# The branch gates of a mixer computed in twelve pairs of seven products, and convolution taps moved to the input projection

## The diff under test

- The 24 gate tiles are taken in twelve pairs. A pair computes two output tiles with seven products, each of four matmuls of 128 x 256, from block matrices and their sums. VectorE makes the sums of the weights (four blocks of sums for each pair) and, once, those of the inputs, in `SQ`; ScalarE copies between banks; the gates go to four buffers `GS` after the sigmoid.
- Each pair is followed by its two projection tiles (4 matmuls of 128 x 512 each), which now go to the auxiliary banks.
- The first product of the first pair stands in the last part of attention, ahead of the last head's transposes.
- 90 of the 124 taps are placed in the input projection and around its norms; five go with each of the pairs 0 to 6 (34 in all).
- The layer norm of the convolution has its first sum after the gates of pair 7, with the two projections of pair 7 before the sum of squares. `qrms`, `kvrms` and `convln` keep their squares elsewhere, since `SQ` holds the sums.
- Slabs: two of gate blocks and one of projection blocks for each pair; 36 in all, as before.

```diff
-          ("branch", 36, 48), ...
+          ("branch", 36, 0), ...
...
 # TensorE
-            def branch(i):
-                for m in range(C8):
-                    t = T0["branch"] + 2 * m
-                    tile(t, Xr, i, 16, 12)
-                    tile(t + 1, [one(ZB[:, bass.ds(i * 4 + k, 1), :]) for k in range(4)], i, 16, 12)
...
-            loop(2, 32, 12, branch)
-            stats("convln", [(merged, 1)], lambda: tile(gate(0), Xr))
...
-            for m in range(2, C8):
-                tile(gate(m), Xr)
-                tile(proj(m), [ZB[:, 8 + k] for k in range(4)])
+            attention("att", latent_values, pool_mixes, lambda: begin_gates(0, None, True))
+            def projection(n):
+                t = proj_tile(n)
+                a_read(pe, t - 4)
+                for k in range(4):
+                    if n == 16:
+                        pe.wait_ge(ln_done, norm_done("convln", k))
+                    mm = pe.matmul(abank(t)[:, :], weights(1), ZB[:, 4 * (n // 8) + k], start=(k == 0), stop=(k == 3))
+                    signal(mm, a_full if k == 3 else None)
...
+            for p in range(12):
+                pair_of_gates(p, None, p == 0, p == 0)
+                st["n"] += 2
+                if p == 7:
+                    stats("convln", [(merged, 1)], lambda: projections(7))
+                else:
+                    projections(p)
             pe.wait_ge(merged, 2)
...
 # one pair of tiles (as in the later stages; begin() is its first product)
+                    product(e, lambda k: total(1, k), lambda k: TS[:, 0, k], True)
+                    pe.wait_ge(st_copy, st_at("copy", stage, p, 1, i))
+                    product(b, lambda k: total(2, k), lambda k: TS[:, 1, k], False)
+                    product(a, lambda k: pair_block(slab, 1, k), lambda k: XE[:, k, 1, 0:H], False)
+                    pe.wait_ge(st_copy, st_at("copy", stage, p, 3, i))
+                    product(c, lambda k: total(0, k), lambda k: TS[:, 2, k], False, 1)
+                    pe.wait_ge(st_sum, st_at("sum", stage, p, 1, i))
+                    product(b, lambda k: total(3, k), lambda k: XE[:, k, 1, H:S], False)
+                    pe.wait_ge(st_sum, st_at("sum", stage, p, 2, i))
+                    product(c, lambda k: pair_block(slab, 3, k), lambda k: TS[:, 3, k], False)
...
 # ScalarE
+            for p in range(12):
+                if p == 8:
+                    squares("convln")
+                    normalise("convln", lambda: copies("gates", 8))
+                else:
+                    copies("gates", p)
+                gate_outputs(p)
...
 # VectorE
+            sums_of_inputs("gates", "ln_in")
...
             for k in range(4):
...
+                if k:
+                    conv_taps((0, 0, 16, 32)[k], (0, 16, 32, 80)[k])
...
             norm_dve("qrms")
+            conv_taps(80, 90)
             norm_dve("kvrms")
...
+            sums_of_weights("gates", 0)
+            for p in range(12):
+                if p and p != 8:
+                    merge(2 * p - 2)
+                    merge(2 * p - 1)
+                if p < 7:
+                    conv_taps(90 + 5 * p, min(93 + 5 * p, 4 * TAPS))
+                third_sum("gates", p)
+                fourth_output("gates", p, GS[:, 2 * (p % 2) + 1, H:S])
+                if p < 7:
+                    conv_taps(min(93 + 5 * p, 4 * TAPS), min(95 + 5 * p, 4 * TAPS))
+                if p == 6:
                     sync()
+                    dve.engine_nop().then_inc(merged, 1)
+                if p < 11:
+                    sums_of_weights("gates", p + 1)
+                if p == 7:
+                    norm_dve("convln", lambda: (merge(14), merge(15)))
+            merge(22)
+            merge(23)
```

More of the change, by code:

```diff
@@ L310, in build @@
             for kind, per, each in (("prod", 7, 2), ("copy", 3, 0), ("sum", 2, 0), ("out", 3, 2), ("weights", 1, 0)):
-                so_far[kind] += per * (22 - plain) + each * plain
+                so_far[kind] += per * (PAIRS[stage] - plain) + each * plain
             so_far["inputs"] += 4
-        AFTER = {"s_in": "sout", "up0": "down0", "up1": "down1"}
+        AFTER = {"gates": "wout", "s_in": "sout", "up0": "down0", "up1": "down1"}
         def st_bank(stage, n):
@@ L428, in build, with proj_tile @@
         LN = {"ln_in": dict(index=0, src=X), "ln2": dict(index=1, src=R)}
[L430 to L434, removed]
+        def proj_tile(n):
+            return A0["proj"] + n if n < 14 else A0["convln"] + n - 13 if n < 16 else A0["proj2"] + n - 16
         block = ctx.enter_context(nc.Block())
@@ L601, in stats @@
                     mm.then_inc(a_full, 1)
-                    t += 1
+                    t += 3
                     if between:
@@ L820, in _, with products_of, shared_banks, eight_products @@
-            gate, proj = conv_gate_tile, conv_proj_tile
-            stats("convln", [(merged, 1)], lambda: tile(gate(0), Xr))
-            tile(gate(1), Xr)
-            tile(proj(0), [ZB[:, 8 + k] for k in range(4)], norm="convln")
-            tile(proj(1), [ZB[:, 8 + k] for k in range(4)])
-            for m in range(2, C8):
-                tile(gate(m), Xr)
-                tile(proj(m), [ZB[:, 8 + k] for k in range(4)])
+            def products_of(stage, norm, between=None):
+                n0, plain, t0 = SLAB0[STAGE_SLABS[stage][0]], PLAIN[stage], ST[stage]["inputs"]
+                assert st["b"] == 0
+                a, e, b, c = (st_bank(stage, n)[:, 0:H] for n in range(4))
+                def shared_banks():
+                    if plain:
+                        pe.wait_ge(st_out, st_at("out", stage, plain, 0))
+                    for out in (b, c):
+                        pe.matmul(out, ident, cstt[:, 0:H], start=True, stop=True)
+                def eight_products():
+                    for h in range(2):
+                        for n in range(4):
+                            slab = n0 + 2 * (n // 2)
+                            if h == 0:
+                                m_read(pe, T0[AFTER[stage]] + n - 4)
+                                if n % 2 == 0:
+                                    pe.wait_ge(slab_full[slab % NS], 16 * (slab // NS + 1))
+                                    pe.wait_ge(slab_full[(slab + 1) % NS], 16 * ((slab + 1) // NS + 1))
+                            for k in range(C8):
+                                if n == 0:
+                                    pe.wait_ge(*done(norm, h, k))
+                                q = ((2, 1), (0, 3))[n % 2][k % 2]
+                                mm = pe.matmul(st_bank(stage, n)[:, HALF[h]], pair_block(slab, q, k // 2),
+                                               X[:, k, HALF[h]], start=(k == 0), stop=(k == C8 - 1))
+                                if h == n == k == 0 or h == 1 and n == 2 and k < 2:
+                                    mm.then_inc(slab_used, 1)
+                                if h == 0 and (n, k) in between:
+                                    between[n, k]()
+                            if h:
+                                mm.then_inc(st_prod, 1)
+                def begin(p, i, first=False):
+                    slab = n0 + STAGE_SLABS[stage][1] * p
+                    if plain or not first:
+                        pe.wait_ge(st_out, st_at("out", stage, p, -1, i))
+                    else:
+                        for n in range(4):
+                            m_read(pe, T0[AFTER[stage]] + n - 4)
+                    for n in (slab, slab + 1):
+                        pe.wait_ge(slab_full[n % NS], lin(i, 16, 16 * (n // NS + 1)))
+                    product(a, lambda k: pair_block(slab, 2, k), lambda k: XE[:, k, 0, 0:H], True,
+                            2 if first and plain else 1, first and not plain, shared_banks if first else None)
+                def product(out, w, v, start, used=0, normed=False, between=None):
+                    for k in range(4):
+                        if normed:
+                            pe.wait_ge(*done(norm, 0, 2 * k))
+                        if between and k == 3:
+                            between()
+                        mm = pe.matmul(out, w(k), v(k), start=start and k == 0, stop=k == 3,
+                                       skip_group_check=not start)
+                        if k < used:
+                            mm.then_inc(slab_used, 1)
+                    mm.then_inc(st_prod, 1)
+                def pair(p, i, first=False, begun=False):
+                    slab = n0 + STAGE_SLABS[stage][1] * p
+                    def total(q, k):
+                        return SUMS[stage][p % 2][:, q, k * P:(k + 1) * P]
+                    if not begun:
+                        begin(p, i, first)
+                    pe.wait_ge(st_weights, st_at("weights", stage, p, 1, i))
+                    if first:
+                        pe.wait_ge(st_inputs, t0 + 1)
+                    product(e, lambda k: total(1, k), lambda k: TS[:, 0, k], True)
```

(167 more changed lines are left out.)

109 lines of the change are left out of this document (22 added, 87 removed).

## The computation

```python
# mixer_sublayer, h: (512, 1024); w_in holds, among others, the three gate matrices
gate[g] = sigmoid(h @ w_gate[g] + b_gate[g])            # g = pool, conv, attention; each (512, 1024)
u       = a * sigmoid(b)                                # (512, 512), two slices of h @ w_in
conv    = silu(layer_norm(causal_dwconv(u, conv_dw, 31 taps) + conv_b))
y       = gate[0] * (pool @ pool_proj) + gate[1] * (conv @ conv_proj) + gate[2] * (mla @ mla_proj)
return y @ w_out
```

## Baseline

| what | value |
|---|---|
| median of 3 runs | 2662.24 us (2659.21 to 2665.75) |
| the profiled execution's own time | 2655.42 us |
| its span | 2653.6 us |
| mean granted TensorE clock | 0.994 of full speed |
| busy over the span: TensorE / VectorE / ScalarE | 2580.8 us (97%) / 1170.4 us (44%) / 555.2 us (21%) |
| busy in 20.8 to 158 us (input projection): TensorE / VectorE | 136.48 / 35.66 us |
| busy in 252 to 430 us (most of the branches): TensorE / VectorE | 172.37 / 105.94 us |

### One profiled run, no edit

One profiled execution on the slowest core, in us unless ns is written; L12 is line 12 of the kernel. 1 busy time (PEld: TensorE's weight loads), 2 busy tenths in 40 slices (PEclk: granted clock), 3 DMA queues, 4 the chain that ended last, 5 costly groups with the idle time before them and its releaser, 6 DMA issues.

```text
span 2653.6 us, 28953 instructions
## 1 busy us (share of the span) xinstructions
PE 2580.8 (97%) x9684; PEld 1711.8 (65%) x9684; DVE 1170.4 (44%) x2144; ACT 555.2 (21%) x1203; POOL 82.0 (3%) x117
## 2 busy tenths in 40 slices
PE   7998999999999999999998999999999999999998
PEld 5445443485444447888745888856844558888667
DVE  4056663152111117646375766621420656666313
ACT  3134001030000003213232322210221433222102
POOL 0001000000000001000020000000000100000000
PEclk9999999999999999999999999999999999999999
DMA  3224221228999953222212222223322013222233
GB/s 137 72 72 167 77 74 64 71 86 291 356 338 333 338 201 112 94 82 91 68 48 72 94 89 82 91 78 113 112 81 74 21 41 103 88 87 87 79 103 127
DMA packets 90082, 317.79 MB, mean 120 GB/s; under 512 B 9552, under 2 KB 13648, under 8 KB 89968
## 3 DMA queue, kind: packets, MB, share of 16 engines
q1 hardware_dynamic: 81120, 283.33, 31.5%
q10 hardware_dynamic: 5152, 19.92, 1.9%
q0 software_dynamic: 3728, 13.44, 1.5%
HBM read 294.56 MB, written 22.02 MB: 119 GB/s over the span
## 4 chain that ended last, share of the span: by engine, by line
PE 94%; DVE 3%; issue 1%; ACT 1%; DMA 1%; ACTq 0%; DVEq 0%; POOL 0%; POOLq 0%
PE bank L576 34%; PE bank L1065 27%; PE bank L899 13%; PE bank L693 3%; PE bank L1044 3%; PE bank L1121 2%; PE bank L715 2%; PE bank L742 1%; PE bank L1130 1%; PE bank L1244 1%; PE bank L1256 1%; PE bank L725 1%; PE bank L610 1%; PE bank L911 1%; PE bank L1181 0%
## 5 line engine op out<-in xcount | busy, mean ns | idle before, releaser
L576 PE MATMUL bank<-arena,ring 128*128 128x256 f32 (+2 forms) x1824 | 557.2, 465 | 2.8 <-DVEq L2177 1.6
L576 PEld LDWEIGHTS bank<-arena,ring 128*128 128x128 f32 x1824 | 346.4, 190 | 208.9 <-issue 177.6
L576 PE MATMUL bank<-X,ring 128*128 128x512 f32 x848 | 369.0, 592 | 0.9 <-ACT arena L1389 0.9
L899 PE MATMUL bank<-arena 128*128 128x512 f32 x768 | 336.1, 597 | 3.0 <-ACT arena L1544 1.9
L1065 PE MATMUL bank<-SQ,arena 128*128 128x256 f32 x1440 | 330.4, 379 | 0.0
L1065 PEld LDWEIGHTS bank<-SQ,arena 128*128 128x128 f32 x1440 | 273.6, 190 | 37.2
L576 PEld LDWEIGHTS bank<-X,ring 128*128 128x128 f32 x848 | 160.9, 190 | 202.9 <-issue 202.8
L899 PEld LDWEIGHTS bank<-arena 128*128 128x128 f32 x768 | 145.7, 192 | 180.6 <-issue 180.6
L1065 PE MATMUL bank<-X,ring 128*128 128x256 f32 x960 | 227.4, 379 | 0.0
L1065 PEld LDWEIGHTS bank<-X,ring 128*128 128x128 f32 x960 | 182.3, 190 | 25.6 <-issue 0.9
L1065 PE MATMUL bank<-SQ,ring 128*128 128x256 f32 x480 | 113.5, 379 | 0.9 <-DVE R L2467 0.9
(11 more groups left out here) (346 smaller groups left out, 2517.2 us busy)
## 6 DMA issues: line engine op xcount, KB each, us to landing
ring<-w_stream SPq DMA_DIRECT2D x336, 512.0 KB, 3.3
arena<-w_stream SPq DMA_DIRECT2D x192, 512.0 KB, 5.7
y_slots<-X ACTq DMA_DIRECT2D x1, 9216.0 KB, 26.3
y_slots<-arena ACTq DMA_DIRECT2D x16, 512.0 KB, 6.7
X<-x_t SPq DMA_DIRECT2D x2, 1024.0 KB, 7.2
x_tok<-arena ACTq DMA_DIRECT2D x1, 2048.0 KB, 6.6
out_t<-X SPq DMA_DIRECT2D x16, 128.0 KB, 2.3
part<-params SPq DMA_DIRECT2D x1, 824.0 KB, 10.5
```

The source lines that it names most:

```text
L576: mm = pe.matmul(mbank(t)[:, 0:width], w, r, start=(k == 0), stop=(k == len(rhs) - 1))
L899: mm = pe.matmul(bank[t % 4][:, :], w_, ERING[:, at:at + S], start=(k == 0), stop=(k == len(lhs) - 1))
```

## Forecast, written ahead of the run

TensorE was taken to bound the branch stage. Gate pairs 20 us, late norm 8 and filler 1.5, less 0.9 for preparing matmuls, gave about 28.5 us saved: 2634 us, range 2627 to 2648.

## Measured

The kernel now needs 1.3% less time.

| what | before | after |
|---|---|---|
| median | 2662.76 us (4 runs, 2659.21 to 2665.75) | 2629.18 us (4 runs, 2621.83 to 2632.5) |
| ratio, 95% interval | | 0.9871 [0.9846, 0.9895] |
| span of the profiled execution | 2653.6 us | 2620.0 us |
| start of the second product of the first pair (before: of the first gate tile) | 245.77 us | 245.42 us |
| start of the output product behind the branches | 509.94 us | 479.83 us |

The kernel became 33.6 us faster by the medians, 1.3%.

A forecast was written before the change was run, and what follows sets the result against it.

The forecast's parts named there:

- the filler in attention: End of attention: the first product may fill a hole, perhaps 1 to 2 us; two preparing matmuls add 0.9 us.
- TensorE bounds the stage: Branch stage: TensorE sets the time, a gate tile taking 6.96 us and a gate with its projection about 10.4.
- pairs run with no waits: Gates: a pair costs 28 x 0.432 = 12.1 us against 13.8 for two gates; twelve pairs give 20 us.
- The late norm of the convolution: Sum of the convolution norm: 5.6 us idle and about 2.5 us of slow matmuls go, 8 in all.
- The cover of the convolution norm by pair 8: Behind pair 7: pair 8 covers the convolution norm, just enough; a few us may be lost.
- VectorE keeps up: Input projection: 48 taps, 36 us, fit into 39.89 us of waiting; pairs: about 10 us of work in 19 us.
- The way to end slower: VectorE's fixed order delays sums by 3 us within every pair and pushes input projection norms late: 2680 us; slower 0.02.

## Review

### Why the prediction was right, and where a term was off

The forecast was 28.5 us less, 2634 us with a range of 2627 to 2648; measured were 2629.18 us, 33.6 less. The main cause of the 33.6 us is the smaller number of matmul columns in the gates. Two gate tiles of 8 matmuls of 512 columns took 13.74 us (four tiles of 20.6 us less two projections of 3.43); a pair of seven products of four matmuls of 256 columns takes 12.09 us. Over twelve pairs that is 19.8 us. With an eighth product put into each pair of the changed kernel, in the same order and with the same sums, the kernel took 2650.4 us, 21.2 more by the medians and 20.7 in the trace, and a pair took 13.82 us, as much as two gate tiles before. So the gain hangs on the count, and nothing else in a pair holds TensorE. The second cause is that TensorE no longer waits for the taps ahead of the sum of the convolution norm (8.3 us). The third is the filler in attention, that is the first product of the first pair and two preparing matmuls, which now stand ahead of the last head's transposes (2.1 us).

Point by point:

- That TensorE bounds the stage and that pairs run with no waits (12.1 us forecast from the later stages of the same kernel): right, 12.09 us. What to read was the length of whole stretches, 240.44 us for 1114 records. The mean of one record in the list of costly groups (379 ns) overlaps with its neighbours', which start 216 ns apart, and would have given 21 us for a pair. The Trainium skill ("Trainium Kernel Development and Optimization", Performance Expectations) calls matmul busy time a bad measure of the distance to peak, since matmuls are pipelined; this trace agrees: the records overlap, and TensorE's busy share is 97% before and 98% after, though the kernel before spent 19.8 us on products that could go.
- The late norm of the convolution, forecast at 8 us (5.6 of idle time and 2.5 of slow matmuls in its sum): right in size. With the taps alone moved in the kernel before, the branch stage took 8.3 us less in the trace and the kernel 7.8 by the medians (2652.99 against 2660.8 us). The slow matmuls go with the clock: the sum took 6.09 us at a granted clock of 0.60 and takes 3.60 at 1.00. The forecast put the gain down to the change as a whole, and the change's wording suggests that the move to the input projection brings it. It doesn't: with all 124 taps kept in the branch stage but ended two tiles earlier, the kernel before took 2652.6 us, the same gain; and the changed kernel with all its taps in the pairs took 2626.8 us, against 2629.18. What held the norm was a merge of 1.4 us and six taps of 4.06 us that stood behind the last projection, with VectorE waiting 3.58 us for TensorE just before them.
- The filler in attention, "perhaps 1 to 2 us", less 0.9 us for the two preparing matmuls, 0.6 net: this term was mis-sized. In the profiled executions it gave 2.1 us: the first product (1.7 us) no longer stands in the branch stage, and the stage's second product starts 0.35 us before the point where the kernel before began its first gate tile. The picture of a hole that takes the filler in was also incomplete. The filler lasts 2.7 us and starts 1.1 us into the idle time, and the transposes behind it start 1.9 us later than in the kernel before (9.72 against 7.86 us behind the last scores). That is paid back by about 2.2 us: the last values take 2.38 us in place of 3.59, the transposes 1.25 in place of 1.37, and a wait of 0.86 us ahead of the first gate tile is absent. The clock is a part that the forecast had no term for: with the first product behind attention the granted clock of the next 7 us was 0.53, the last values took 4.44 us, and the second product came 3.8 us later behind the scores. The sum by what was measured is 19.8 + 8.3 + 1.7 + 0.35, about 30.1 us, against 28.5 forecast.
- The cover of the convolution norm by pair 8, "just enough; a few us may be lost": no time was lost. Behind the norm's second sum TensorE's lines follow each other with no idle time.
- VectorE keeps up in the input projection (right: where it waited 39.89 us for TensorE there, it still waits 8.26) and in the pairs (right: in the changed kernel TensorE waits for nothing from the second product of the first pair to the last projection).
- The way to end slower, sums delayed within every pair by VectorE's fixed order, exists but did not come up here, where a pair has five taps. With eighteen taps in one run ahead of the sums in each of seven pairs the kernel took 2674.08 us, slower than before; with the same taps split ten ahead and eight behind it took 2626.8 us.
- The last 3.5 us between the profiled executions (33.6 less 30.1) were no part of the forecast. They are two groups of eight matmuls in the expert stage that took 8.76 and 8.84 us in one execution and 7.11 and 7.13 in the other, with a granted clock of 0.81 and 1.00 in the first of them. The same code showed both lengths among the experiments, and everything behind the branches took 2140.2 to 2148.8 us over the eight profiled executions. The causes above account for 30.1 us; that the medians differ by 33.6 us, as the spans do, is in part chance: the interval of the ratio, 0.9846 to 0.9895, is 28 to 41 us of 2662.76.

### What to carry to other kernels

Cost a restructured matmul stage from the length of whole stretches of the same instruction in the same kernel, and then ask only whether each wait between the products has cover. When an engine with spare time is named as what ended a wait, look at what it did last before it: the order of its queue can be at fault and not its load, and then ending the side work earlier does as much as moving it away. Work that needs nothing from a latency-bound stage, one whose steps wait for one another, is well put into its holes: what overruns the hole delays the stage (here 1.9 of 2.7 us), but it keeps the clock for what follows (here worth 3.0 us). Count both.

### What the runs showed of the hardware

- A hole of 1.9 us in attention, behind other short ones, was followed by 7.3 us at a granted clock of 0.53; with 2.7 us of matmuls started in that hole the next stretch was granted 1.00. Four profiled executions had no filler there: three were granted 0.53 and one, of the kernel before, 0.70 (last values 4.44, 4.36, 4.54 and 3.59 us), so the penalty differs from one execution to the next. The four with the filler were all granted 1.00 (2.38 us each). The two levels are 1.2 and 2.4 GHz: ten records of transposes took 2.19 us near the lower and 1.25 at the upper. The Trainium skill ("TensorE: Matmul & The Clock Gate", What's actually happening) says that the default is the throttled state and that activity releases it; the trace agrees, since added activity removed the slow stretch.
- Where a pair's sums came about 4.5 us late (all eighteen taps ahead of them), TensorE lost not only the waiting (4.0 to 5.3 us in a pair, 31.2 in seven) but up to 1.9 us on the product behind it (3.78 against 1.89 us) and up to 1.0 on the next (2.89 against 1.89): 46.5 us over seven pairs, 6.6 each.
